# Two output projections split by input branch, with the group norm by halves

**Profile.** How to read it: one execution, slowest core, us unless ns; L and a number is a source line. 1 busy time by engine, 2 the same in 40 slices (tenths; PEclk the granted TensorE clock), 3 DMA queues, 4 the chain that set the end, 5 groups by cost and what they waited for, 6 DMA issues and landing times.

```text
span 2198.2 us, 26140 instructions
## 1 busy us (share of the span) xinstructions
PE 2094.4 (95%) x9664; PEld 1322.2 (60%) x9665; DVE 568.9 (26%) x1247; ACT 402.1 (18%) x765; POOL 6.6 (0%) x24
## 2 busy tenths in 40 slices
PE   8988899999999999999998898999999999999999
PEld 6677333333343343333333766878888886878888
DVE  4633111111111111111111276121000792220001
ACT  4431111111111111111111122120000132220000
POOL 0000000000000000000000000000000000000000
PEclk9998899999999999999999899999999999999999
DMA  8244699999999989999999523324444423324420
GB/s 323 87 168 175 245 422 422 422 422 422 398 357 410 422 353 363 421 422 422 422 422 422 219 95 134 138 92 144 150 150 152 170 96 116 133 96 153 151 79 20
DMA packets 78301, 562.24 MB, mean 256 GB/s; under 512 B 8832, under 2 KB 9216, under 8 KB 10144
## 3 DMA queue, kind: packets, MB, share of 16 engines
q1 hardware_dynamic: 77328, 554.94, 63.5%
q0 software_dynamic: 912, 6.42, 0.7%
HBM read 557.14 MB, written 4.19 MB: 255 GB/s over the span
## 4 chain that ended last, share of the span: by engine, by line
PE 79%; DMA 13%; DVE 4%; ACT 2%; issue 1%; SPq 0%; DVEq 0%; ACTq 0%
PE bank L421 31%; DMA ring<-in_stream 13%; PE bank L747 12%; PE bank L1039 7%; PE bank L766 6%; PE bank L718 3%; PE bank L700 3%; PE bank L796 3%; DVE B L2030 2%; PE bank L732 2%; PE bank L559 2%; PE bank L816 1%; ACT B L1107 1%; PE bank L709 1%; PE bank L1060 1%
## 5 line engine op out<-in xcount | busy, mean ns | idle before, releaser
L421 PE MATMUL bank<-xn,ring 128*128 128x256 f32 x2272 | 499.6, 381 | 12.1 <-DVE xn L1730 7.5
L421 PEld LDWEIGHTS bank<-xn,ring 128*128 128x128 f32 x2272 | 432.4, 191 | 75.3 <-issue 8.9
L747 PE MATMUL bank<-ring,B 128*64 128x512 f32 x1920 | 431.9, 599 | 22.6 <-DMA ring<-in_stream 20.5
L1107 ACT ACTIVATE B<-bank 128x512 f32<-128x512 f32 (+4 forms) x293 | 152.4, 530 | 1219.4 <-PE bank L421 429.4
L747 PEld LDWEIGHTS bank<-ring,B 128*64 128x64 f32 x1920 | 130.9, 137 | 301.5 <-issue 229.4
L766 PE MATMUL bank<-ring,B 128*64 128x512 f32 x960 | 212.6, 595 | 0.0
L1039 PE MATMUL bank<-B,ring 128*128 128x256 f32 x704 | 155.2, 379 | 0.0
L1039 PEld LDWEIGHTS bank<-B,ring 128*128 128x128 f32 x704 | 133.8, 190 | 18.2
L766 PEld LDWEIGHTS bank<-ring,B 128*64 128x64 f32 x960 | 66.3, 137 | 125.0 <-issue 125.0
L1817 DVE TENSOR_TENSOR B<-bank,mbias 128x512 f32<-128x512 f32 x34 | 23.5, 692 | 406.4 <-PE bank L732 406.4
L421 PE MATMUL bank<-B,ring 128*128 128x256 f32 x512 | 111.6, 380 | 1.9 <-ACT B L1107 1.4
(11 more groups left out here) (304 smaller groups left out, 1412.4 us busy)
## 6 DMA issues: line engine op xcount, KB each, us to landing
ring<-in_stream SPq DMA_DIRECT2D x524, 1024.0 KB, 15.5
mem_kv<-ring POOLq DMA_DIRECT2D x2, 1024.0 KB, 6.9
B<-mem_kv POOLq DMA_DIRECT2D x2, 1024.0 KB, 6.0
xT<-in_x SPq DMA_DIRECT2D x1, 1024.0 KB, 5.1
ring<-in_mem SPq DMA_DIRECT2D x1, 1024.0 KB, 18.3
mem_kv<-xg POOLq DMA_DIRECT2D x1, 1024.0 KB, 4.5
xg<-mem_kv POOLq DMA_DIRECT2D x1, 1024.0 KB, 5.3
out_y<-xT SPq DMA_DIRECT2D x4, 256.0 KB, 2.3
```

The lines of the kernel that those rows point to most:

```text
L421: mm = pe.matmul(dst[:, m, :], tile(u, m * C + k), rhs[:, k, :], start=(k == 0), stop=(k == C - 1))
L747: mm = pe.matmul(PS[4 + kind][NARROW * h:NARROW * (h + 1), :], xs[:, k % 4, NARROW * (k // 4):NARROW * (k // 4 + 1)], ring[:, expert_slot( ...
L1107: return act.activation(out_, in_, fn, **kw)
```

**Timings so far.**

| | before |
|---|---|
| time, median of 3 runs | 2197.97 us |
| the profiled execution's own time | 2200.09 us |
| its span in the profile | 2198.2 us |
| TensorE (PE) busy | 2094.4 us, 95% |
| VectorE (DVE) busy | 568.9 us, 26% |
| ScalarE (ACT) busy | 402.1 us, 18% |
| mean granted TensorE clock | 0.987 |
| chain that ended last | PE 79%, DMA 13%, DVE 4%, ACT 2% |

**Reference program.**

```python
# first block: attention and a gated recurrence (LRU), each with a norm of its own
attn = block_attention(q, k, v)                     # 8 heads of 64
lru = (h_f + h_b) * jax.nn.gelu(lru_gate)
mixed = jnp.concatenate([rms_norm(attn, attn_out_g[l]),
                         rms_norm(lru, lru_out_g[l])], axis=-1)
x = x + mixed @ w_out[l]
x = x + moe_ffn(rms_norm(x, norm2_g[l]), ...)       # 32 experts, 4 of them for each token
...
# second block, first layer: sparse attention and pooling
a = dsa_attention(q, k, v, iq, iw, ik)              # 4 heads of 128
b = multiscale_pool(u, pool_w) * pool_scale
h = h + jnp.concatenate([a, b], axis=-1) @ w_out
h = h + cross_attn(...)                             # keys and values come from mem
```

**Patch.** The last key chunk and the recurrent branch's squares, sum, square root and scaling move in between the heads 5, 6 and 7; the attention branch keeps its own behind the heads. Each projection unit is run in two parts, `part_linear`: first its sum over the chunks 4 to 7, for all four units, then its sum over the chunks 0 to 3, added in the same banks. In the first block both parts stand behind the heads, and the attention branch's sum stands between the first parts; in the second block the first part of one unit stands ahead of each of the 4 heads.

```diff
--- before.py
+++ after.py
@@ -463,6 +463,20 @@
                     if fill and j == 0:
                         fill()
 
+            def part_linear(u, bank, rhs, ks, opens, ready):
+
+                if opens:
+                    await_unit(u)
+                for m in range(2):
+                    for k in ks:
+                        if m == 0 and ready:
+                            pe.wait_ge(ready[0], ready[1] + k)
+                        mm = pe.matmul(two(bank)[:, m, :], tile(u, m * C + k), rhs[:, k, :],
+                                       start=(opens and m == 0 and k == ks[0]),
+                                       stop=(not opens and k == ks[-1]), skip_group_check=True)
+                if not opens:
+                    mm.then_inc(S["units_done"], 1)
+
             def heads(first, count, score, output, fill=None, fill_sum=None):
 
 
@@ -578,8 +592,18 @@
                 if a < 2:
                     pe.wait_ge(S["cv_ready"], a + 1)
                     values(0, a + 2, a)
-                elif a < 5:
+                elif a < 6:
                     memory_key(a - 2)
+                elif a == 6:
+                    pe.wait_ge(S["cv_ready"], 4)
+                    group_sum(1, PS[1])
+
+            def group_sum(g, bank):
+
+                pe.wait_ge(S["osq_ready"], 2 - g)
+                for c in range(4):
+                    mm = pe.matmul(bank[:, 0:T], tb("ones"), sq[:, 4 * g + c, :], start=(c == 0), stop=(c == 3))
+                mm.then_inc(S["ostat_mm"], 1)
 
             def memory_key(j):
 
@@ -610,7 +634,7 @@
                 mm.then_inc(S["ksum_mm"], 1)
 
             def fill_sum(a):
-                if 2 <= a < 5:
+                if 2 <= a < 6:
                     key_sums(0, a - 2, 4 + a % 2, T)
 
 
@@ -628,22 +652,19 @@
                 return mm
 
             heads(0, 8, score1, output1, memory_fill, fill_sum)
-            memory_key(3)
-            pe.wait_ge(S["o_ready"], 8)
-            key_sums(0, 3, 4, T)
-
-            for g in range(2):
-                pe.wait_ge(S["osq_ready"], g + 1)
-                for c in range(4):
-                    mm = pe.matmul(two(6)[:, g, :], tb("ones"), sq[:, 4 * g + c, :], start=(c == 0),
-                                   stop=(c == 3))
-                mm.then_inc(S["ostat_mm"], 1)
-            pe.wait_ge(S["mixed_ready"], 8)
-            def spread_keys():
-                key_scales(0, 0, 5)
-                key_scales(0, 1, 7)
-
-            output_linear(AT["w_out"], xn, None, spread_keys)
+            LRU, ATT = (4, 5, 6, 7), (0, 1, 2, 3)
+            pe.wait_ge(S["ck_raw"], 4)
+            pe.wait_ge(S["ostd_ready"], 1)
+            for j in range(2):
+                part_linear(AT["w_out"] + j, j, xn, LRU, True, (S["mixed_ready"], -3) if j == 0 else None)
+            group_sum(0, PS[6])
+            for j in range(2, 4):
+                part_linear(AT["w_out"] + j, j, xn, LRU, True, None)
+            for j in range(4):
+                part_linear(AT["w_out"] + j, j, xn, ATT, False, (S["mixed_ready"], 5) if j == 0 else None)
+                if j == 0:
+                    key_scales(0, 0, 5)
+                    key_scales(0, 1, 7)
             pe.wait_ge(S["kn_ready"], 2)
 
 
@@ -957,10 +978,18 @@
                 return mm
 
             pe.wait_ge(S["dv_ready"], 2)
-            heads(8, 4, score2, output2)
-            pe.wait_ge(S["pool_mix"], 4)
-            pe.wait_ge(S["o_ready"], 12)
-            output_linear(AT["ab_out"], mix)
+            def pooled_part(a):
+
+                j = a - 8
+                if j == 0:
+                    pe.wait_ge(S["pool_mix"], 4)
+                elif j >= 2:
+                    pe.wait_ge(S["nmax_ready"], a + 1)
+                part_linear(AT["ab_out"] + j, j, mix, (4, 5, 6, 7), True, None)
+
+            heads(8, 4, score2, output2, pooled_part)
+            for j in range(4):
+                part_linear(AT["ab_out"] + j, j, mix, (0, 1, 2, 3), False, (S["o_ready"], 9) if j == 0 else None)
 
             def cross(l):
                 cq, c_o = AT[f"cq{l}"], AT[f"co{l}"]
@@ -1231,22 +1260,31 @@
                     last = f(kst[l][:, 2 * j + c, :], two(bank)[:, c, :], ACT.Identity, scale=V(f"ckg{l}", c))
                 last.then_inc(S["ck_raw"], 1)
 
-            def key_deviation(j, bank):
+            def key_sum(j, bank):
                 act.wait_ge(S["ksum_mm"], j + 1)
                 chain.mark(f(ksum[:, 2 * j:2 * j + 2], PS[bank][:, T:T + 2], ACT.Copy))
-                if j == 3:
-                    chain.settle()
-                    f(ksum[:, 0:8], ksum[:, 0:8], ACT.Sqrt, scale=1.0 / T, bias=V("eps6")).then_inc(S["kstd_ready"], 1)
+
+            def group_deviation(g, bank):
+                act.wait_ge(S["ostat_mm"], 2 - g)
+                f(std[:, T * g:T * (g + 1)], bank[:, 0:T], ACT.Sqrt, scale=1.0 / 512, bias=V("eps5"))\
+                    .then_inc(S["ostd_ready"], 1)
 
             def memory_fill(a):
                 if a < 2:
                     copy_values(0, a + 2, a)
-                elif a < 5:
+                elif a < 6:
                     key_chunk(0, a - 2, 0)
+                if a == 5:
+                    act.wait_ge(S["lru_ready"], 1)
+                    f(sq[:, 4:8, :], xc[:, :, :], ACT.Square).then_inc(S["osq_ready"], 1)
+                if a == 6:
+                    group_deviation(1, PS[1])
+                    chain.settle()
+                    f(ksum[:, 0:8], ksum[:, 0:8], ACT.Sqrt, scale=1.0 / T, bias=V("eps6")).then_inc(S["kstd_ready"], 1)
 
             def fill_sum(a):
-                if 2 <= a < 5:
-                    key_deviation(a - 2, 4 + a % 2)
+                if 2 <= a < 6:
+                    key_sum(a - 2, 4 + a % 2)
 
             for i in range(2):
                 copy_values(0, i, i)
@@ -1260,14 +1298,9 @@
                                     bank[64 * (a // 4):64 * (a // 4) + 64, 0, :], ACT.Copy),
                   memory_fill, fill_sum)
 
-            key_chunk(0, 3, 0)
             act.wait_ge(S["o_ready"], 8)
             f(sq[:, 0:4, :], at1[:, :, :], ACT.Square).then_inc(S["osq_ready"], 1)
-            act.wait_ge(S["lru_ready"], 1)
-            f(sq[:, 4:8, :], xc[:, :, :], ACT.Square).then_inc(S["osq_ready"], 1)
-            act.wait_ge(S["ostat_mm"], 2)
-            f(std[:, :], PS[6][:, :], ACT.Sqrt, scale=1.0 / 512, bias=V("eps5")).then_inc(S["ostd_ready"], 1)
-            key_deviation(3, 4)
+            group_deviation(0, PS[6])
             for j in range(4):
                 squares(1, j)
             deviation(1, "eps5")
@@ -1707,6 +1740,17 @@
                 if a == 5:
                     dve.wait_ge(S["units_done"], 2)
                     memory(1)
+                if a == 7:
+                    scale_group(1)
+
+            def scale_group(g):
+
+                dve.wait_ge(S["ostd_ready"], 2 - g)
+                link(dve.reciprocal(rinv[:, T * g:T * (g + 1)], std[:, T * g:T * (g + 1)]))
+                src, gain = ((at1, "attn_g"), (xc, "lru_g"))[g]
+                for k in range(4):
+                    stt(xn[:, 4 * g + k, :], src[:, k, :], V(gain, k), rinv[:, T * g:T * (g + 1)],
+                        ALU.mult, ALU.mult).then_inc(S["mixed_ready"], 1)
 
             def key_reciprocals(l):
                 dve.wait_ge(S["kstd_ready"], l + 1)
@@ -1723,12 +1767,7 @@
                 o.then_inc(S["kn_ready"], 1)
 
             heads(0, 8, 0.125, between=lru_tail)
-            dve.wait_ge(S["ostd_ready"], 1)
-            link(dve.reciprocal(rinv[:, :], std[:, :]))
-            for k in range(C):
-                src, g = (at1, "attn_g") if k < 4 else (xc, "lru_g")
-                stt(xn[:, k, :], src[:, k % 4, :], V(g, k % 4), rinv[:, T * (k // 4):T * (k // 4) + T],
-                    ALU.mult, ALU.mult).then_inc(S["mixed_ready"], 1)
+            scale_group(0)
             key_reciprocals(0)
             scale_keys(0, 0, 5)
             scale_keys(0, 1, 7)
```

**Effect.** The edit saved 0.97% of the run time.

The changed kernel takes 2179.03 us (median of 4 runs, 2176.55 to 2180.02) against 2198.35 us (median of 4 runs beside it, 2197.59 to 2205.97): 19 us faster by the medians. The ratio, which takes in all of these runs, is 0.9903, 95% interval 0.9890 to 0.9916, so 0.97% or some 21 us.

A forecast was written before the change was run, and what follows sets the result against it. Where the change acts, TensorE waits for the chain from head to head, then the norm; weights are not the limit there. 2198 - 11 (first stage) - 5.6 (second stage) = 2181.5 us; predicted 2182, range 2175 to 2190.

The forecast's parts named there:

- an 11 us earlier end: First stage: recurrent halves and attention sum cover the attention half's norm, so the projection ends at about 197, not 207.9 us.
- a part of its first unit (9.55 us) at the lower clock: First projection of the kernel before: its first unit took 9.55 us against 6.91 of the others, seemingly partly at lower clock.
- Heads of the first stage: First block: with key sums, recurrent sum and a table load between heads 6 and 7, heads end at about 166, not 153.7.
- The step that the key chunk, moved ahead of head 5: First block's heads: TensorE was busy 6.18 of 9.10 us there, so the chunk hides only some 2 us.
- The second stage's term: Sparse heads and their projection: heads grow from 16.70 to about 25 us, 13.8 of 27.9 behind them go: 5.6 won.
- That the gain reaches the end: Experts: both stages' gains reach the end, as an earlier first expert starts the stream of weights earlier by as much.
- The feared way to the other side: First projection: gaps between heads drop TensorE's clock for all four units, doubling their 27.7 us, about 2209; slower overall 0.03.

**Why the prediction was right, and which of its terms were off.**

**The cause.** TensorE no longer waits where an attention stage ends. The half of the projection that reads the other branch fills the time in which ScalarE and VectorE finish the attention half, and TensorE's clock stays up through it. With the first projection undivided and all else of the change kept, the kernel took 2190.9 us against 2179.0 of the changed kernel (and 2179.6 of one beside it that had the projection divided and only a key chunk moved back): dividing that projection is worth some 11 us. With only the second block's projection divided the kernel took 2190.0 us against 2201.4 us of the kernel before beside it, ratio 0.9948.

**Waits alone were not the whole of it.** For the first stage, from head 4's value product to the end of the first projection, the forecast counted an 11 us earlier end, and the trace shows 11.1: 207.9 before, 196.5 after, of which 0.3 lie ahead of the stage. But it told of this as work that covers waits. It noted that the kernel before seemed to run a part of its first unit (9.55 us) at the lower clock, and gave this no term of its own. Filling the waits of the undivided projection with 14 useless matmuls, which hide nothing, took the stage from 62.9 to 59.1 us in one trace of each; dividing brings it to 52.9. So of the 10 us that dividing gives in the stage, 3.8 are the higher clock and 6.2 are hidden time. The matmuls show it themselves: the attention sum took 3.75 us with the projection undivided and 1.73 us in the changed kernel, the first unit 8.74 us against 6.91 for two halves. That filled waits keep the clock up is shown best for the first unit, directly behind one of them; ahead of the sum the clock was back (at 164.62) before the first useless matmul began (165.59).

The Trainium skill's page "TensorE: Matmul & The Clock Gate", section "HAM oscillation — how this bites in real kernels", tells of short pieces of matmul work with waits for DMA between them, behind which each next piece starts at the lower clock. The traces here agree, with a wait on VectorE in that place: with the first projection undivided the granted clock was 0.50 in the projection's first 2 us, behind 4.06 us of idle time, and with useless work in that wait it was 1.00.

**The stretch behind the first projection was left out of the sum.** From the projection's end to the first expert it took 26.0 to 26.1 us in the three kernels whose projection began at the lower clock (the kernel before, the one with only the second block's projection divided, the one with the first projection undivided), and 24.5 to 24.9 in the four where it did not, the one with useless matmuls included. That is 1.5 us for the changed kernel that the forecast did not have; why the clock falls later in that stretch was not tried.

**Heads of the first stage.** With the key chunk and the recurrent norm between them they were to end at about 166 us and ended at 165.4. The step that the key chunk, moved ahead of head 5, would hide some 2 us in the gaps there did not hold: with the chunk put back behind the heads the stage took 51.5 us instead of 52.9, and the kernel 2179.6 us, the same.

**The second stage's term was mis-sized.** The forecast was 5.6 us, from heads that would take 25 us with the pooled halves in them (13.8 us of halves less 8.3 us of longer heads is 5.5, which is also what its sum of 2181.5 us holds); they took 23.1, TensorE being idle for 1.4 us of it instead of 8.4, and the stage won 7.7 us between the two traces. It is more where the undivided heads lose the clock: in the trace of the kernel with only the first stage changed, heads and projection took 49.4 us, 12.5 more than in the changed kernel, at a clock of 0.79 in the heads. The kernel before held the clock in these heads in the one execution that was traced; its 15 runs beside the experiments took 2198.1 to 2206.0 us at mean clocks of 0.982 to 0.988, the changed kernel's four 2176.6 to 2180.0 at 0.989 to 0.991, which fits a clock that falls there in some executions and not in others, and does not show it. The three terms as measured, 11.1, 1.5 and 7.7, give 20.3 us, beside 19.3 by the medians and 18.5 to 24.2 by the interval of the ratio; the forecast's 16.6 lacked the second and part of the third.

**That the gain reaches the end held.** The first expert starts 12.9 us sooner (221.06 against 233.97). The kernel with only the first stage changed kept that start (221.03) and was 0.62% faster than the kernel before, so the stream of weights did not swallow it. A smaller lead can go: with the key chunk put back the first expert started 2.0 us sooner still, and the last one's weights were used only 0.1 us sooner (1175.3 against 1175.4). The feared way to the other side, all four units at the lower clock, did not come: it was the kernel before that ran a part of the projection so, and in the changed one the projection held a clock of 1.00.

**What to carry to other kernels.**

Where a projection sums over two branches that end at different times, run the early branch's part of all its units into the banks first and add the late branch's part, so that the late branch's norm is covered by matmuls. Price a wait of TensorE not by its length alone: read how long the same matmuls take just behind it, and if they are longer there than elsewhere, filling the wait can win that back too. Moving work into gaps between heads was worth nothing here by itself: the key chunk fitted as well behind the heads, where the recurrent halves and it left no wait.

**What the runs showed of the hardware that was not expected.**

The kernel with useless matmuls in its waits was faster: 14 of them, 6.0 us of TensorE's time by the distances of their starts (1.7 and 4.3), and 5.4 us less in all by the medians (2190.9 to 2185.4; ratios to the kernel before 0.9945 and 0.9931, with overlapping intervals). In the traces 3.8 us of it stand in the stage; the lead was then lost at a wait of 5.95 us ahead of the second expert, and 4.0 us of it were there again behind the experts, where a wait of 4.1 us is missing; the profile shows no cause for either. And a gap of 2.0 us between the heads was followed by matmuls at the lower clock (2.03 us for a product that takes 1.13) even in the changed kernel, where it cost some 1.4 us (0.9 in that product, 0.5 in the transposes behind it): the projection's first half, which began 4.5 us later, ran at the full clock again.
